# Pool and query projections together by quarters of the model width, in the opening of a two-block transformer kernel

**Profile.** One profiled execution on the slowest core, in us unless ns is written; L12 is line 12 of the kernel. 1 busy time (PEld: TensorE's weight loads), 2 busy tenths in 40 slices (PEclk: granted clock), 3 DMA queues, 4 the chain that ended last, 5 costly groups with the idle time before them and its releaser, 6 DMA issues.

```text
span 827.5 us, 12096 instructions
## 1 busy us (share of the span) xinstructions
PE 805.6 (97%) x4426; PEld 665.5 (80%) x4426; DVE 556.1 (67%) x971; ACT 467.3 (56%) x885; POOL 45.2 (5%) x63
## 2 busy tenths in 40 slices
PE   5999999999999999999999999999999999999996
PEld 2798757788888888788888888887677888888885
DVE  2389666778887766677666665597676676676652
ACT  4582576666445553665555554675776565555542
POOL 1010000100000000100000000059000000000000
PEclk9999999999999999999999999999999999999999
DMA  9997872349876655078666655195124486666501
GB/s 360 409 378 283 345 281 77 102 137 363 284 263 225 222 186 178 25 243 261 207 196 213 200 168 168 43 352 159 50 79 128 128 278 208 203 202 205 177 1 51
DMA packets 45243, 166.28 MB, mean 201 GB/s; under 512 B 4992, under 2 KB 5120, under 8 KB 44928
## 3 DMA queue, kind: packets, MB, share of 16 engines
q1 hardware_dynamic: 44896, 164.98, 58.4%
q10 hardware_dynamic: 288, 0.52, 0.2%
HBM read 164.43 MB, written 1.05 MB: 200 GB/s over the span
## 4 chain that ended last, share of the span: by engine, by line
PE 76%; ACT 1%; issue 1%; DVE 1%; POOL 0%; POOLq 0%; ACTq 0%; DVEq 0%
PE ps L1501 24%; PE ps L1503 13%; PE ps L1528 12%; PE ps L1530 11%; PE ps L1532 11%; PE ps L1725 1%; PE ps L1769 1%; PE ps L1808 1%; PE ps L1750 1%; PE ps L1974 0%; ACT PT L538 0%; PE ps L1727 0%; PE ps L1521 0%; PE ps L1523 0%; PE ps L1522 0%
## 5 line engine op out<-in xcount | busy, mean ns | idle before, releaser
L979 DVE TENSOR_TENSOR lo<-raw,hi 128x1024 fp32r<-128x1024 f32 (+2 forms) x247 | 293.8, 1217 | 98.3 <-ACT hi L526 98.2
L1501 PE MATMUL ps<-T,hi 128*128 128x512 f32 x864 | 303.7, 392 | 0.0
L526 ACT ACTIVATE hi<-raw 128x1024 fp32r<-128x1024 f32 (+2 forms) x247 | 249.5, 1044 | 15.3 <-DMA raw<-in_w_in_v 6.7
L1503 PE MATMUL ps<-T,lo 128*128 128x256 f32 x864 | 243.5, 282 | 0.0
L1501 PEld LDWEIGHTS ps<-T,hi 128*128 128x128 f32 x864 | 162.2, 188 | 35.2
L1528 PE MATMUL ps<-hi,T 128*128 128x512 f32 (+2 forms) x500 | 168.9, 396 | 0.4 <-DVE T L1217 0.4
L1530 PE MATMUL ps<-lo,T 128*128 128x512 f32 (+2 forms) x500 | 165.7, 389 | 0.0
L1532 PE MATMUL ps<-hi,T 128*128 128x512 f32 (+2 forms) x500 | 165.5, 389 | 0.0
L1503 PEld LDWEIGHTS ps<-T,lo 128*128 128x128 f32 x864 | 163.1, 189 | 2.4
L1532 PEld LDWEIGHTS ps<-hi,T 128*128 128x128 f32 x500 | 93.8, 188 | 19.7
L1530 PEld LDWEIGHTS ps<-lo,T 128*128 128x128 f32 x500 | 93.9, 188 | 19.1
(11 more groups left out here) (221 smaller groups left out, 758.1 us busy)
## 6 DMA issues: line engine op xcount, KB each, us to landing
raw<-in_ffn_down SPq DMA_DIRECT2D x44, 512.0 KB, 3.6
raw<-in_ffn_gate SPq DMA_DIRECT2D x40, 512.0 KB, 4.3
raw<-in_ffn_up SPq DMA_DIRECT2D x40, 512.0 KB, 4.2
raw<-in_w_mlp_out SPq DMA_DIRECT2D x32, 512.0 KB, 4.4
raw<-in_w_mlp_in SPq DMA_DIRECT2D x28, 512.0 KB, 4.2
raw<-in_w_mod_p SPq DMA_DIRECT2D x24, 512.0 KB, 6.6
raw<-in_w_mod_c SPq DMA_DIRECT2D x16, 512.0 KB, 5.9
raw<-in_w_out SPq DMA_DIRECT2D x16, 512.0 KB, 4.6
```

The lines of the kernel that those rows point to most:

```text
L526: e.activation(HI[SLOT[h]][:, 0:w], raw[n % RAW][:, 0:w], ACT.Copy).then_inc(s_hi, 1)
L979: e.tensor_tensor(LO[SLOT[h]][:, 0:w], raw[n % RAW][:, 0:w], HI[SLOT[h]][:, 0:w], ALU.subtract).then_inc(s_lo, 1)
L1501: e.matmul(o, a[:, k * P:(k + 1) * P], X[:, k].rearrange("p s w -> p (s w)"), start=(k == 0), stop=(k == KT - 1), skip_group_check=True)
L1503: m = e.matmul(o[:, 0:L], b[:, k * P:(k + 1) * P], Xh[:, k, :], start=False, stop=(k == KT - 1), skip_group_check=True)
```

**Starting point.**

| | before |
|---|---|
| median of 3 runs | 830.24 us (828.61 to 830.35) |
| profiled execution | 829.34 us, span 827.5 us |
| busy: TensorE (PE), VectorE (DVE), ScalarE (ACT), GpSimd (POOL) | 805.6 (97%), 556.1 (67%), 467.3 (56%), 45.2 us (5%) |
| first four of 40 slices (20.7 us each), PE | 5, 9, 9, 9 tenths busy |
| the same, DVE | 2, 3, 8, 9 |
| the same, ACT | 4, 5, 8, 2 |
| the same, DMA engines | 9, 9, 9, 7 |
| granted TensorE clock | 0.999 of full speed |

**Task.**

```python
mod_x = (jax.nn.silu(c) @ w_mod[l] + b_mod[l])[:, None, :]
mod_c = jax.nn.silu(c_ctx) @ w_mod[l] + b_mod[l]
sh1, sc1, gt1, sh2, sc2, gt2 = jnp.split(mod_x, N_MOD, axis=-1)
csh1, csc1, cgt1, csh2, csc2, cgt2 = jnp.split(mod_c, N_MOD, axis=-1)
h_x = _modulate(x, g_pre_mix[l], sh1, sc1)       # rmsnorm(x) * gain * (1 + scale) + shift
h_c = _modulate(ctx, g_pre_mix[l], csh1, csc1)
u_x, q_x, k_x, v_x = _project(h_x, w_in[l])
u_c, q_c, k_c, v_c = _project(h_c, w_in[l])
attn_x = _neighbourhood_attention(q_x, k_x, v_x, k_c, v_c, rpb[l])
mix_x = jnp.concatenate([_pool_mixer(u_x, pool_w[l], pool_scale[l]), attn_x], axis=-1) @ w_out[l]
...
```

**Modification.** The weights of pool and query are laid out by 256 rows of the width and all 512 columns, so that one chunk of each belongs to one quarter of `x`. In the stream a quarter's four modulation chunks now stand ahead of its pool and query chunk; the context comes ahead of the last pool chunk. TensorE multiplies a quarter of `x` with both chunks, into one bank for each of four column groups (pool in the left half, query in the right). The fold of the row groups is now four transposes of 128 x 128 and a sum by VectorE. The context's four turns stand behind all pool and query products; ScalarE and VectorE share the evictions (even and odd column groups) and the scaling of the turned context.

```diff
--- before.py
+++ after.py
@@ -62,9 +62,9 @@
     u, q, k, v = ([("w_in_" + name, j, 1024, "H") for j in range(4)] for name in "uqkv")
     s = []
     for j in range(4):
-        s += u[j:j + 1] + c[4 * j:4 * j + 4]
+        s += c[4 * j:4 * j + 4] + u[j:j + 1] + q[j:j + 1]
     o = [("w_out", j, 1024, "H") for j in range(8)]
-    s += q + k[0:1] + d[0:1] + k[1:2] + d[1:3] + k[2:] + d[3:8] + v[0:1] + d[8:11] + v[1:2] + d[11:13] + v[2:3] + d[13:]
+    s += k[0:1] + d[0:1] + k[1:2] + d[1:3] + k[2:] + d[3:8] + v[0:1] + d[8:11] + v[1:2] + d[11:13] + v[2:3] + d[13:]
     s += v[3:4] + o[0:4] + c[16:] + o[4:]
     mi = 0
     for n, (what, f) in enumerate(mlp_order(FM, MLP_LAG)):
...
@@ -395,7 +397,7 @@
             for n, (name, j, w, kind) in enumerate(plan):
                 if n == 0:
                     e.dma_start(x[:, :, :], t["x"].rearrange("(i p) d -> p i d", p=P)).then_inc(s_x, 16)
-                if n == CH_AT["w_in_q", 0]:
+                if n == CH_AT["w_in_u", 3]:
                     e.dma_start(cx, t["ctx"].rearrange("(i p) d -> p i d", p=P)).then_inc(s_cx, 16)
                 if n == CH_AT["w_in_k", 0]:
                     e.dma_start(silr, row[5:6, :].partition_broadcast(P)).then_inc(s_row, 16)
@@ -564,51 +566,60 @@
                     e.wait_ge(s_rowT, j - 1)
                 e.activation(rows_of(PT[0], j % 2), ps[j % 2][:, :], ACT.Copy).then_inc(s_rowA, 1)
 
+            def first_rounded(c, j):
+
+                for k in (2 * j, 2 * j + 1):
+                    if c == 0:
+                        e.wait_ge(s_xTa, k + 1)
+                    elif j % 2:
+                        e.wait_ge(s_xTd, k - j)
+                    else:
+                        e.wait_ge(s_xTa, 8 + k - j + 1)
+                    e.activation((Xh, Hh)[c][:, k, :], xT[:, k, c * L:(c + 1) * L], ACT.Copy).then_inc(s_Th1, 1)
+
             def first_turned(c, j):
 
-                n0, sl = 8 * c + 2 * j, slice(c * L, (c + 1) * L)
                 if c == 0:
                     e.wait_ge(s_mod, 3 * j + 3)
                 e.wait_ge(s_xTp, 4 * c + j + 1)
                 for k in (2 * j, 2 * j + 1):
-                    src, dst = ps[2 + j % 2][:, (k % 2) * L:(k % 2 + 1) * L], xT[:, k, sl]
+                    src, dst = ps[2 + j % 2][:, (k % 2) * L:(k % 2 + 1) * L], xT[:, k, c * L:(c + 1) * L]
                     if c == 0:
                         src, dst = by_rows(src), by_columns(dst)
-                    e.activation(dst, src, ACT.Identity, bias=modc[:, 2 * k + c:2 * k + c + 1],
-                                 scale=A1[:, 2 * k + c:2 * k + c + 1]).then_inc(s_xTa, 1)
-                for k in (2 * j, 2 * j + 1):
-                    e.wait_ge(s_xTa, 8 * c + k + 1)
-                    e.activation((Xh, Hh)[c][:, k, :], xT[:, k, sl], ACT.Copy).then_inc(s_Th1, 1)
+                    at = 2 * k + 1 - c
+                    e.activation(dst, src, ACT.Identity, bias=modc[:, at:at + 1], scale=A1[:, at:at + 1]).then_inc(s_xTa, 1)
+                first_rounded(c, j)
+
+            def pool_and_query(a):
+
+                if a < 3:
+                    e.wait_ge(s_uq, a + 1)
+                else:
+                    e.wait_ge(s_used, CH["w_in_q", 3] + 1)
+                e.activation(by_rows(uT[:, a, 8:8 + L]), by_columns(ps[ROT[a]][:, 0:L]), ACT.Copy).then_inc(s_u, 1)
+                e.activation(qT[:, a, :], ps[ROT[a]][:, L:2 * L], ACT.Copy, scale=0.125).then_inc(s_q, 1)
 
             first_norm(0)
             first_norm(1)
-            split(0)
             for j in range(4):
                 quarter_part(j)
-                if j < 3:
-                    split(j + 1)
+                split(CH["w_in_u", j])
                 first_turned(0, j)
-            split(4)
+                split(CH["w_in_q", j])
             first_norm(2)
+            first_norm(3)
             e.wait_ge(s_uz, 1)
-            for g in range(4):
-                h = CH["w_in_u", g]
-                e.wait_ge(s_used, h + 1)
-                e.activation(by_rows(uT[:, g, 8:8 + L]), by_columns(ps[ROT[g]][:, 0:L]), ACT.Copy).then_inc(s_u, 1)
-                if g == 0:
-                    first_norm(3)
-                if g == 3:
-                    for j in range(4):
-                        first_turned(1, j)
-                split(h + RING)
+            pool_and_query(0)
+            split(CH["w_in_k", 0])
+            first_turned(1, 0)
+            pool_and_query(2)
+            first_rounded(1, 1)
+            first_turned(1, 2)
+            split(CH["w_in_k", 1])
+            first_rounded(1, 3)
             e.wait_ge(s_row, 16)
             e.activation(silr, silr, ACT.Silu).then_inc(s_silr, 1)
-            for a in range(4):
-                h = CH["w_in_q", a]
-                if a:
-                    split(CH["w_in_k", a])
-                e.wait_ge(s_used, h + 1)
-                e.activation(qT[:, a, :], ps[ROT[a]][:, 0:L], ACT.Copy, scale=0.125).then_inc(s_q, 1)
+            split(CH["w_in_k", 3])
             for a in range(4):
                 h = CH["w_in_k", a]
                 e.wait_ge(s_used, h + 1)
@@ -1001,15 +1012,36 @@
 
             def quarter_columns(j):
 
-                sl, bl, at = slice(4 * j, 4 * j + 4), slice(2 * j, 2 * j + 2), ps[j % 2]
+                sl, bl, r = slice(4 * j, 4 * j + 4), slice(2 * j, 2 * j + 2), rowc[:, 8 * (j % 2):8 * (j % 2) + 8]
                 e.wait_ge(s_rowT, j + 1)
-                e.tensor_tensor(pairs(modc[:, sl]), pairs(at[:, 4:8]), twice(col("b_sh1")[:, bl]),
-                                ALU.add).then_inc(s_mod, 1)
+                if j >= 2:
+                    e.wait_ge(s_mod, 3 * j - 3)
+                e.tensor_reduce(r.rearrange("p (b c) -> p b c", c=2),
+                                ps[j % 2][:, :].rearrange("p (b s c) -> p b c s", b=4, s=4)[:, :, 0:2, :], AX_X,
+                                ALU.add).then_inc(s_modr, 1)
+                e.wait_ge(s_modr, j + 1)
+                e.tensor_tensor(pairs(modc[:, sl]), pairs(r[:, 4:8]), twice(col("b_sh1")[:, bl]), ALU.add).then_inc(s_mod, 1)
                 e.wait_ge(s_sc1b, 1)
-                e.tensor_tensor(pairs(A1[:, sl]), pairs(at[:, 0:4]), twice(sc1b[:, bl]), ALU.add).then_inc(s_mod, 1)
+                e.tensor_tensor(pairs(A1[:, sl]), pairs(r[:, 0:4]), twice(sc1b[:, bl]), ALU.add).then_inc(s_mod, 1)
                 e.wait_ge(s_mod, 3 * j + 2)
                 e.tensor_tensor(pairs(A1[:, sl]), pairs(A1[:, sl]), twice(col("g_mix")[:, bl]),
                                 ALU.mult).then_inc(s_mod, 1)
+
+            def pool_and_query(a):
+
+                if a < 3:
+                    e.wait_ge(s_uq, a + 1)
+                else:
+                    e.wait_ge(s_used, CH["w_in_q", 3] + 1)
+                e.tensor_copy(by_rows(uT[:, a, 8:8 + L]), by_columns(ps[ROT[a]][:, 0:L])).then_inc(s_ud, 1)
+                e.tensor_scalar(qT[:, a, :], ps[ROT[a]][:, L:2 * L], 0.125, None, ALU.mult).then_inc(s_qd, 1)
+
+            def context_turned(j):
+
+                e.wait_ge(s_xTp, 4 + j + 1)
+                for k in (2 * j, 2 * j + 1):
+                    e.tensor_scalar(xT[:, k, L:2 * L], ps[2 + j % 2][:, (k % 2) * L:(k % 2 + 1) * L], A1[:, 2 * k:2 * k + 1],
+                                    modc[:, 2 * k:2 * k + 1], ALU.mult, ALU.add).then_inc(s_xTd, 1)
 
             def first_low(c, j):
                 sl = slice(c * L, (c + 1) * L)
@@ -1021,29 +1053,32 @@
             first_sum(1)
             first_scaled(0)
             first_scaled(1)
-            split(0)
             for j in range(4):
                 quarter_columns(j)
-                if j < 3:
-                    split(j + 1)
+                split(CH["w_in_u", j])
                 first_low(0, j)
-            split(4)
+                split(CH["w_in_q", j])
             first_sum(2)
             first_sum(3)
             first_scaled(2)
             first_scaled(3)
-            for g in range(4):
-                if g == 3:
-                    for j in range(4):
-                        first_low(1, j)
-                split(lead(CH["w_in_u", g] + 1))
+            e.wait_ge(s_uz, 1)
+            pool_and_query(1)
+            split(CH["w_in_k", 0])
+            first_low(1, 0)
+            context_turned(1)
+            pool_and_query(3)
+            first_low(1, 1)
+            first_low(1, 2)
+            context_turned(3)
+            first_low(1, 3)
 
             split(CH["w_in_k", 3])
 
             def window(g):
 
                 before, n = uT[:, g, :], (WIN[g - 1] if g else 0)
-                e.wait_ge(s_u, g + 1)
+                e.wait_ge((s_u, s_ud)[g % 2], g // 2 + 1)
                 e.wait_ge(s_pwz, 1)
                 for s in range(g + 1):
                     a0, a1 = (1, 0) if s == 0 else (1 << (s - 1), 1 << (s - 1))
@@ -1486,12 +1521,6 @@
                 e.matmul(o, a, u[1], start=False, stop=False)
                 return e.matmul(o, b, u[0], start=False, stop=(k == KT - 1))
 
-            def wstat(h, bank, rows):
```

(118 more changed lines are left out.)

**Outcome.** Run time went up by 0.98%.

The changed kernel takes 837.48 us (median of 4 runs, 835.41 to 839.85) beside 829.61 us before (median of now 4 runs): slower by 0.98%, ratio 1.0098, 95% interval [1.0086, 1.011], +7.9 us. The profiled execution took 835.41 us with a span of 833.6 us (829.34 and 827.5 us before), that is +6.1 us. The other three runs were 1.8 to 4.4 us longer than the profiled one, at a mean granted TensorE clock of 0.991 to 0.995 instead of 0.998.

The account below looks back on a forecast made before the run. TensorE was taken as the limit ahead of the keys, VectorE close behind. The first value chunk, 7.4 us late less 1.15 us slack, costs TensorE about 6 us, giving 835.2 us, between 831.3 and 838.2.

Parts of the forecast that it names:

- TensorE saves little: Ahead of the keys: four foldings of 1.05 us become transposes, the first modulation chunk comes earlier; about 3 us saved.
- waits 3.15 us more at the quarters: TensorE at the quarters' folds: too little work covers the chain to the low part; about 0.9, 0.9 and 1.35 us idle.
- pool and query end near 53 us, as before: End of the pool and query products on TensorE: near 53 us, unchanged, with the savings set against the added waits.
- The context goes behind everything: Context behind all query blocks: turning, rounding and low parts take about 8 us; last low part near 61.4 us, 8.5 later.
- VectorE's queue behind it is as long as before: VectorE behind the context: same queue, one key chunk (1.1 us) less, so the first value chunk is about 7.4 us late.
- TensorE loses 6 us after a slack of 1.15 us: Start of the values: the first value chunk's lateness, less the 1.15 us it was ready early, costs TensorE about 6 us.
- Some may come back: After TensorE's loss of about 6 us: part of it might be regained; no size given.
- the share of the quarters: Pool and query quarters: about 3 us saved against waits of about 0.9, 0.9 and 1.35 us, ending near 53 us as before.
- The fold: Folding of the row groups on TensorE: four foldings of 1.05 us become transposes of about 0.6 us.

**Why the forecast of a slower kernel held, and what it left out.**

The change makes the kernel 7.9 us slower (837.48 us beside 829.61), mainly because VectorE comes 7.13 us later to the low part of the first value chunk (82.17 us instead of 75.04), and TensorE has to wait for it: the value projection starts at 83.44 us instead of 77.41, and hardly anything is added behind that. Before, TensorE had no gap from 13 us to the values and found that chunk ready.

Two things make VectorE late, and two variants of the changed kernel show it. With the context's load, norm and turns moved back among the quarters, the kernel stood 4.1 us over the kernel before instead of 7.9. With the fold also put one column group earlier in each quarter, so that more of the query block covers the quarter's chain and the waits of TensorE there shrink, it stood 1.6 us over. In the profiles of all three the values start 1.27 or 1.28 us behind the start of VectorE's low part (82.17 and 83.44 us, then 79.76 and 81.03, then 76.34 and 77.62): both causes act by the same queue.

- *TensorE saves little (about 3 us), waits 3.15 us more at the quarters, and pool and query end near 53 us, as before.* In the changed kernel they did: the context's turns, next in order, started at 53.09 us. "As before" was wrong: before, the queries ended at 55.1 us, with 2.1 us of the context's turns among them. That the end came out to 0.1 us is partly luck. The waits were forecast as 0.9, 0.9 and 1.35 us and were 1.08, 1.09 and 1.53 us; a fourth, of 1.01 us for the low part of the last query chunk, was not foreseen; and the waits for modulation chunks grew from 9.5 to 10.3 us, although the first came 1.2 us sooner. So TensorE must have saved about as much more than the sum had as it waited more; where, no row shows.
- *The context goes behind everything, takes about 8 us, and its last low part ends near 61.4 us instead of 52.9.* It took 7.95 us and ended at 61.04 us. Moving only the context's turns behind the queries in the kernel before cost 10.4 us, by a wait of 5.22 us ahead of the keys that the changed kernel does not have; so the place of the context alone can slow a kernel by this much.
- *VectorE's queue behind it is as long as before, the first value chunk is 7.4 us late, and TensorE loses 6 us after a slack of 1.15 us.* The chunk was 7.13 us late and the values started 6.03 us late. TensorE reached them 3.6 us late by itself, behind its waits for the context and for a key chunk, and then waited 2.4 us. Leaving out five of VectorE's sums ahead of that chunk brought the changed kernel from 837.48 to 834.42 us and left the kernel before where it was (829.04 us beside 829.36): the wait on VectorE's queue is new, and VectorE had been just fast enough.
- *Some may come back.* Nothing did. The profiled execution was 6.1 us longer, as the sum says; the median was 7.9 us longer. The 1.8 us between them are a term that the sum lacked, probably TensorE's clock: the other three runs had a mean granted clock of 0.991 to 0.995, and three profiles of variants with the same or like waits show TensorE at half its clock for about 3 us behind them. That the same happened in the three runs without a profile is inferred from their mean clock and not shown.
- *What the argument had wrong is the share of the quarters.* It charged them nothing on balance (3 us saved, 3.15 us waited). But before, the context was turned within the same time, and the last quarter's columns came at 36.3 us, not at 43.2 us; the context's norms stand behind that quarter on ScalarE. So moving the context forward alone, from which the author then expected 8 us, won 3.8 us. Of the rest, 2.5 us went when the fold was put one column group earlier. VectorE's new share of the evictions and of the context's scaling was not tested alone.
- *The fold.* That the transposes are quicker was right, and they took 0.60 us, as forecast. With the old fold put back the changed kernel was 3 to 4 us slower still (840.34 us), where at most 1 us was expected; 1.76 us of it are there when the last quarter's columns start, the rest was not traced, and TensorE's clock was below full in that profile.

**What to carry to other kernels.**

When a change sets products one after the other that used to fill each other's gaps, walk one round of the chain across the engines (here columns, scaling, rounding and low part: 2.9 us from the fold's end at 23.35 us to the next product at 26.28 us) and subtract what the busy engine has to do meanwhile; the remainder is paid in every round. Before work is moved behind a stage, read how long ahead of its use the first result of each other engine's queue is ready (here 1.15 us): what delays that queue beyond this was paid by TensorE here, even though the queue itself was no longer than before. A step that looks neutral because it takes as long as before is not neutral if other work used to be done within it.

**What the runs showed of the hardware.**

TensorE's granted clock fell to half (1.2 instead of 2.4 GHz) behind gaps of about a microsecond, and not in every execution. In the changed kernel and in its variant with five of VectorE's sums left out, TensorE's instructions up to here are the same, with waits of 1.5 and 1.0 us ahead of 46 and 48 us. The windows of one microsecond (after the width: PE, PEld, DVE, ACT and POOL busy with counts, then the granted clock, DMA share, GB/s), first of the changed kernel:

```profile
48.00:49.00 1.00, 0.96 (x8) 0.97 (x9) 0.19 (x1) 1.00 (x4) 0.55 (x1) 1.00 1.00 410
49.00:50.00 1.00, 1.00 (x11) 1.00 (x10) 0.80 (x2) 1.00 (x5) 0.51 (x1) 1.00 1.05 430
```

Then of the variant without the sums, where the clock fell once more around 60 us, behind the waits of 0.77 and 1.38 us for the context:

```profile
47.00:48.00 1.00, 0.16 (x1) 0.16 (x2) 1.00 (x2) 1.00 (x5) 0.00 (x0) 0.99 0.98 401
48.00:49.00 1.00, 1.00 (x6) 1.00 (x7) 0.00 (x0) 0.97 (x4) 0.55 (x1) 0.50 1.08 442
49.00:50.00 1.00, 1.00 (x6) 1.00 (x6) 0.87 (x2) 0.51 (x2) 0.70 (x1) 0.50 0.99 406
50.00:51.00 1.00, 1.00 (x7) 1.00 (x6) 0.68 (x1) 1.00 (x2) 0.28 (x1) 0.50 1.04 426
51.00:52.00 1.00, 1.00 (x9) 1.00 (x9) 0.21 (x2) 0.15 (x1) 0.00 (x0) 0.80 1.04 422
...
59.00:60.00 1.00, 1.00 (x5) 0.81 (x4) 0.63 (x3) 1.00 (x4) 0.00 (x0) 0.50 0.00 0
60.00:61.00 1.00, 1.00 (x4) 0.80 (x3) 1.00 (x4) 0.98 (x2) 0.00 (x0) 0.50 1.01 212
```

The busy time of TensorE shows 1.00 at either clock. The counts take in matmuls that are still under way from the microsecond before; by the timelines a matmul of 256 columns starts every 0.12 us at full clock (the changed kernel, 49 to 50 us) and every 0.21 us at half (the variant, the same stretch). By the Trainium skill, page "TensorE: Matmul & The Clock Gate", section "What's actually happening", a clock gate lets through a share of the pulses, half or all, by how busy TensorE has been recently, and the number of matmuls that run slow at the start of a kernel varies from run to run. The rows agree with the two levels, and show such a difference in mid-kernel: 1.00 and 0.50 behind the same waits.
